# A first MLP whose context rows are computed in pieces between the experts' panels

### Which function is being tuned?

```python
x = first_block(...)          # ends in a mixture of 32 experts and a norm
# second block, layer 0 (retention), both streams
y, yc = retention_mixer(h, hc, ret_w_in[j], ret_w_o[j], ...)
x = layer_norm(ALPHA * x + g1 * y, ln_g[i, 0], ln_b[i, 0])
h = x * (1.0 + sc2) + sh2
x = layer_norm(ALPHA * x + g2 * sq_relu_mlp(h, mlp_w1[i], mlp_w2[i]), ln_g[i, 1], ln_b[i, 1])
ctx = layer_norm(ALPHA * ctx + g1c * yc, ln_g[i, 0], ln_b[i, 0])
hc = ctx * (1.0 + sc2c) + sh2c
ctx = layer_norm(ALPHA * ctx + g2c * sq_relu_mlp(hc, mlp_w1[i], mlp_w2[i]), ln_g[i, 1], ln_b[i, 1])
# layer 1 (neighbourhood attention over x and ctx), then an MLP on x alone

def sq_relu_mlp(h, w1, w2):   # 1024 -> 4096 -> 1024
    return jnp.square(jax.nn.relu(h @ w1)) @ w2
```

### What was edited?

The context's rows leave the first MLP (and its norm leaves retention's tail). Their MLP becomes 64 half-unit pieces, `hid` and `sum`, behind a `stat`, a `norm`, a `gate` and two `feat` pieces, all in the list of the context's pieces: 144 in place of 75. They are spread over the same 90 points and two last ones, so that some points hold two pieces. The first MLP's weights are read twice, once for the pieces and once for the latent rows. The first MLP runs on two tiles. Retention's casts on ScalarE and VectorE are put in another order, and the context half of the next stage's features is turned in the first MLP's last turn.

```diff
+    work += [("stat", 0, 0), ("norm", 0, 0), ("gate", 1, 0), ("feat", 1, 0), ("feat", 1, 1)]
+    work += [(kind, i, part) for i in range(8) for kind in ("hid", "sum") for part in range(4)]
     for kind, i, part in work:
-        weights = kind in ("q", "k", "v", "g", "out")
+        weights = kind in ("q", "k", "v", "g", "out", "hid", "sum")
...
     number = POINTS * TURNS
-    at = [None] * (number + 2)
-    for n, p in enumerate(pieces[:-2]):
-        at[n * (number - 3) // (len(pieces) - 3)] = p
-    at[number:] = pieces[-2:]
+    at = [[] for _ in range(number + 2)]
+    for n in range(len(pieces) - 2):
+        at[n * number // (len(pieces) - 2)].append(n)
+    for n in range(2):
+        at[number + n].append(len(pieces) - 2 + n)
...
# GpSimd: the loads
+                if h < 16 * RET_HEADS:
+                    w = a["units_b"][n]
+                else:
+                    w, first = a["panels_m0"][n // 2], first + n % 2 * UNIT
+                pool.dma_start(context_raw(h), w[:, first:first + HALF]).then_inc(cx_in[h % 3], 16)
...
# TensorE: the pieces (the same wait on cx_free ahead of a piece that opens a product)
-                opens = p.part % 2 == 0 if p.kind == "out" else p.kind == "feat" or p.part == 0
+                opens = p.part % 2 == 0 if p.kind in ("out", "hid", "sum") else p.kind == "feat" or p.part == 0
                 if opens and p.fills:
                     pe.wait_ge(cx_free, p.fills)
...
# TensorE: the first MLP
-                with turns(pe, 3, {lo_units: 8, hid_tiles: 8, out_tiles: 2 * tiles}) as i:
+                with turns(pe, 3 if context is None else 2, {lo_units: 8, hid_tiles: 8, out_tiles: 2 * tiles}) as i:
+                    turn()
+                if context is not None:
+                    turn(context)
-            mlp(4)
+            mlp(True, context_features)
...
# VectorE: what empties the new products
+                if p.kind == "hid" and p.part % 2:
+                    for u in range(2):
+                        b = tile(u)[:, 0:SEQ]
+                        m = ts(cq[:, u, :], b, 0.0, None, ALU.max)
+                        if u == 0:
+                            m.then_inc(cx_free, 1)
+                    c_step(m)
+                    c_step(tt(cq[:, :, :], cq[:, :, :], cq[:, :, :], ALU.mult))
+                    rows = slice(p.part - 1, p.part + 1)
+                    c_step(copy(crot_hi[:, rows, :], cq[:, :, :]))
+                    tt(crot_lo[:, rows, :], cq[:, :, :], crot_hi[:, rows, :], ALU.subtract).then_inc(cx_free, 1)
+                if p.kind == "sum" and p.part % 2:
+                    s = slice(256 * (p.part - 1), 256 * (p.part - 1) + 512)
+                    for t in range(XT):
+                        product = ctmp if p.part < 2 or p.head < 7 else gtmp[:, t, :]
+                        tt(product, tile(t)[:, :], cgate[:, s], ALU.mult).then_inc(cx_free, 1)
+                        dve.wait_ge(cx_free, p.fills + t + 1)
+                        c_step(tt(tok[:, XT + t, s], tok[:, XT + t, s], product, ALU.add))
```

More of the change, by code:

```diff
@@ L119, in context_unit @@
 def context_unit(h):
+    if h >= 16 * RET_HEADS:
+        i, at = divmod(h - 16 * RET_HEADS, 8)
+        first = 8 * (i // 2)
+        n = 2 * (i % 2) + at // 2 if at < 4 else 4 + 2 * (at // 2 - 2) + i % 2
+        return first + n, at % 2
     i, at = divmod(h, 16)
@@ L646, in program @@
         c_pieces, c_units, c_fills = context_pieces()
+        c_gated = [p.fills + 2 for p in c_pieces if p.kind == "gate"][-1]
         kept = [[p.fills + 2 for p in c_pieces if p.head == i and (p.kind, p.part) in (("k", 1), ("v", 3))]
@@ L749, in program @@
         csT = cWe
+        c_shift = cv.rearrange("p a b -> p (a b)")
         ctmp = carve(0, 512)
@@ L755, in banks_of @@
         def banks_of(p):
-            return bank[4:6] if p.kind == "out" and p.part >= 2 and p.head == RET_HEADS - 1 else cbank
+            return bank[4:6] if p.kind == "sum" and p.part >= 2 and p.head == 7 else cbank
         def context_raw(h):
@@ L792, in nat_upper @@
         def nat_upper(n):
+            if n == 0:
+                return w_hi[:, 0]
             if n >= 12 and n % 2:
@@ L985, in _ @@
                     pool.wait_ge(cx_used, h - 2)
-                pool.dma_start(context_raw(h), a["units_b"][n][:, half * HALF:half * HALF + HALF]).then_inc(cx_in[h % 3], 16)
-                i = h // 16
+                first = half * HALF
+                if h < 16 * RET_HEADS:
[3 more added lines that the diff above has]
+                pool.dma_start(context_raw(h), w[:, first:first + HALF]).then_inc(cx_in[h % 3], 16)
+                i = h // 16
+                if h == 16 * RET_HEADS + 2:
+                    pool.wait_ge(cx_free, c_gated)
+                    pool.dma_start(flat(cg), param_row(a["ln_g_2"][0, 0], D)).then_inc(ctx_in, 16)
+                    pool.dma_start(c_shift, param_row(a["ln_b_2"][0, 0], D)).then_inc(ctx_in, 16)
+                if h >= 16 * RET_HEADS:
+                    continue
                 if h % 16 == 7:
@@ L1146, in context, with context_piece @@
             def context(point):
-                last = at_point[point - 1] if point else None
+                for n in at_point[point]:
+                    context_piece(n)
+            def context_piece(n):
+                last = c_pieces[n - 1] if n else None
                 if last and (last.kind, last.part) == ("g", 3):
@@ L1153, in context @@
                     act.activation(cg[:, 1, :], cbank[1][:, :], ACT.Silu).then_inc(cx_free, 1)
-                coming = at_point[point + 1] if point + 1 < len(at_point) else None
+                coming = c_pieces[n + 1] if n + 1 < len(c_pieces) else None
                 if coming and coming.unit is not None:
@@ L1160, in context @@
                     act.copy(chi[:, h % 2, :], context_raw(h)).then_inc(cx_hi, 1)
-                if last and last.kind == "gate":
+                if last and (last.kind, last.head) == ("gate", 0):
                     c_asked.get()
@@ L1167, in context @@
                     c_answered.send(act.activation(cWe[:, :, :], cWe[:, :, :], ACT.Exp, scale=lgam[:, last.head + 4:last.head + 5]))
-                if last and last.kind == "mix":
+                if last and last.kind in ("mix", "stat"):
+                    tiles = slice(0, XT) if last.kind == "mix" else slice(XT, 2 * XT)
                     c_asked.get()
-                    c_answered.send(act.activation(std[:, 0:XT], mv[:, 0:XT, 1], ACT.Sqrt))
+                    c_answered.send(act.activation(std[:, tiles], mv[:, tiles, 1], ACT.Sqrt))
             y_panels, y_gates = Count(), Count()
@@ L1245, in _ @@
             upper(3)
+            upper(4)
             decays(0)
-            upper(4)
             values_out(0, 3)
@@ L1263, in _ @@
                 if more:
+                    upper(n + 2)
                     upper(n + 3)
@@ L1266, in _, with mlp_parts @@
                     upper(n + 5)
+                    upper(n + 6)
                     decays(i + 1)
-                    upper(n + 6)
                     values_out(i + 1, n + 5)
                     upper(n + 7)
+                if i == 0:
+                    root(2, 2)
             hi, rect, rect_others, rect_units = Count(), Count(), Count(), Count()
-            def mlp_parts(tiles):
-                at_slots, width = split_slots(tiles), tiles * P
+            def mlp_parts():
+                at_slots, width = split_slots(XT), XT * P
                 ahead = len(at_slots) - 1
@@ L1279, in upper @@
                     act.wait_ge(unit_in[n % 4], hi.dma(4))
-                    act.wait_ge(unit_done, hi.at(3 - len(at_slots)))
+                    if hi.turn is not None or hi.n > 1:
+                        act.wait_ge(unit_done, hi.at(3 - len(at_slots)))
                     act.copy(at_slots[n % len(at_slots)][0], units[:, n % 4]).then_inc(hi_ready, 1)
@@ L1305, in mlp_parts @@
                 asked_go.get()
[L1306 to L1317, removed]
+                upper(0)
+                upper(1)
+                root(2)
+                feature_values(0)
+                upper(2)
                 with turns(act, 3, {hi: 8, rect: 8, rect_others: 4, rect_units: 8}) as i:
@@ L1335, in probabilities @@
                                    accum_out=nden[:, t, h:h + 1]).then_inc(probs_ready, 1)
+            act.wait_ge(unit_done, hi.at(-1))
+            nat_unit(0)
+            asked.get()
+            act.wait_ge(hid_split, rect.at(2))
+            feature_values(1)
             root(2)
-            act.wait_ge(unit_done, hi.at(2))
-            nat_unit(0)
-            root(2, 2)
             feature_values(0)
-            feature_values(1)
             for n in range(1, 3):
@@ L1833, in context, with context_piece @@
             def context(point):
-                p = at_point[point]
-                if p is None:
+                for n in at_point[point]:
+                    context_piece(c_pieces[n])
+            def context_piece(p):
```

(186 more changed lines are left out.)

33 lines of the change are left out of this document (15 added, 18 removed).

### Where does the old version spend its time?

How to read it: one execution, slowest core, us unless ns; L and a number is a source line. 1 busy time by engine, 2 the same in 40 slices (tenths; PEclk the granted TensorE clock), 3 DMA queues, 4 the chain that set the end, 5 groups by cost and what they waited for, 6 DMA issues and landing times.

```text
span 2522.4 us, 41739 instructions
## 1 busy us (share of the span) xinstructions
PE 2348.6 (93%) x17364; PEld 1544.5 (61%) x17364; DVE 1328.0 (53%) x2620; ACT 578.3 (23%) x737; POOL 76.1 (3%) x129
## 2 busy tenths in 40 slices
PE   6998989999999999999999889979999989986998
PEld 5887743443444344434443577758888877765987
DVE  2456455433433443344334766667544576676876
ACT  0221121112121111111101334433212233332432
POOL 0000010000000000000000000000000000000000
PEclk9999989999999999999999999989999999998999
DMA  8778889999999999999999434433222212332651
GB/s 339 308 303 336 333 317 400 400 419 418 410 416 418 418 418 419 420 417 416 419 420 403 186 118 147 149 113 102 100 100 100 92 75 101 111 108 84 227 190 67
DMA packets 101733, 677.11 MB, mean 268 GB/s; under 512 B 11424, under 2 KB 12080, under 8 KB 26624
## 3 DMA queue, kind: packets, MB, share of 16 engines
q1 hardware_dynamic: 85904, 616.93, 61.9%
q0 software_dynamic: 15664, 57.77, 6.1%
HBM read 670.46 MB, written 4.19 MB: 267 GB/s over the span
## 4 chain that ended last, share of the span: by engine, by line
PE 79%; DVE 12%; DMA 5%; ACT 2%; issue 2%; SPq 0%; DVEq 0%; ACTq 0%
PE bank L261 24%; PE bank L2146 10%; PE bank L2127 9%; PE bank L1879 3%; DMA hT<-in_panels_e 3%; PE bank L1534 3%; PE bank L2013 2%; PE bank L1391 2%; PE bank L1864 2%; PE bank L1903 2%; PE bank L2223 2%; DMA ring<-in_units_a 2%; PE bank L1793 1%; PE bank L2002 1%; PE bank L2044 1%
## 5 line engine op out<-in xcount | busy, mean ns | idle before, releaser
L261 PE MATMUL bank<-hid,scratch 128*32 128x512 f32 x816 | 339.1, 594 | 0.0
L261 PE MATMUL bank<-hT,scratch 128*32 128x512 f32 x784 | 337.7, 598 | 0.0
L261 PE MATMUL bank<-rows,scratch 128*32 128x512 f32 x1112 | 173.5, 603 | 6.8 <-DMA hT<-in_panels_e 6.8
L261 PE MATMUL bank<-yacc,scratch 128*32 128x512 f32 x1128 | 174.4, 595 | 0.0
L261 PE MATMUL bank<-diag_gtmp,scratch 128*32 128x512 f32 x1128 | 173.3, 592 | 0.8 <-DMA hid<-in_panels_e 0.8
L261 PE MATMUL bank<-cst,scratch 128*32 128x512 f32 x1112 | 170.5, 593 | 2.3 <-DMA hT<-in_panels_e 2.1
L2912 DVE TENSOR_SCALAR scratch<-bank 128x512 f32<-128x512 f32 x32 | 22.1, 692 | 225.7 <-PE bank L261 225.7
L3431 DVE TENSOR_TENSOR w_lo<-ring,w_hi 128x2048 fp32r<-128x2048 f32 x46 | 105.4, 2291 | 67.6 <-ACT w_hi L1281 67.4
L1281 ACT CAST w_hi<-ring 128x2048 fp32r<-128x2048 f32 x48 | 91.2, 1902 | 158.2 <-PE bank L2146 144.7
L2127 PE MATMUL bank<-hT_hi,w_hi 128*128 128x512 f32 (+1 forms) x352 | 126.0, 358 | 0.8 <-ACT mtmp L1292 0.5
L2127 PE MATMUL bank<-hT_hi,w_lo 128*128 128x512 f32 (+1 forms) x352 | 125.1, 355 | 0.0
(11 more groups left out here) (642 smaller groups left out, 5438.4 us busy)
## 6 DMA issues: line engine op xcount, KB each, us to landing
hid<-in_panels_e SPq DMA_DIRECT2D x96, 1024.0 KB, 13.2
hT<-in_panels_e SPq DMA_DIRECT2D x94, 1024.0 KB, 14.1
ring<-in_units_a SPq DMA_DIRECT2D x88, 1024.0 KB, 7.2
ring<-in_panels_m SPq DMA_DIRECT2D x64, 1024.0 KB, 5.0
yacc<-in_panels_e SPq DMA_DIRECT2D x48, 1024.0 KB, 9.6
diag_gtmp<-in_panels_e SPq DMA_DIRECT2D x48, 1024.0 KB, 11.6
rows<-in_panels_e SPq DMA_DIRECT2D x47, 1024.0 KB, 10.5
cst<-in_panels_e SPq DMA_DIRECT2D x47, 1024.0 KB, 11.3
```

The costliest lines, as they stand in the source:

```text
L261: m = self.pe.matmul(b[s:s + STRIP, :], lhs(k)[:, s:s + STRIP], v, start=(first and k == 0), stop=(k == KT - 1))
```

### What were the times without the change?

| what | value |
|---|---|
| time, median of 3 runs | 2533.36 us (2521.98 to 2534.71) |
| profiled execution: its own time | 2524.14 us |
| profiled execution: span | 2522.4 us |
| TensorE busy | 2348.6 us (93%) |
| VectorE busy | 1328.0 us (53%) |
| ScalarE busy | 578.3 us (23%) |
| moved by DMA | 677.11 MB, mean 268 GB/s |
| chain that ended last | PE 79%, DVE 12%, DMA 5%, ACT 2%, issue 2% |

### What happened to the run time?

Slower: a run takes 4.9% more time than it did.

The changed kernel takes 2654.68 us (median of 4 runs, 2649.32 to 2661.57) against 2532.0 us for the kernel before on the same chip (4 runs, 2521.98 to 2534.71): a ratio of 1.0494, 95% interval 1.0477 to 1.0512, slower by 123 us. The profiled execution spans 2647.5 us, 125.1 us more than that of before.

A forecast was written before the change was run, and what follows sets the result against it. TensorE was taken to bound both the experts' stage and the first MLP. Gains of 169, 10 and 15 us against costs of 193 and 70 us gave about +70 us: 2600 us predicted, between 2535 and 2660.

The forecast's parts named there:

- What the first MLP gives back: First MLP, bound by TensorE: turns fall from 87.0 to 44.8 us, 4 x 42.2 = 169 us less; retention may add 15.
- What the moved work costs TensorE: Between the experts: `hid` and `sum` products come back as 185 us, plus some 8 us for transposes, gate and norm.
- The waits for panels: Experts' stage: of 35 us idle, some 10 us come back, since a longer turn loosens the DMA.
- The waits when one product follows another inside a point: Shared points between experts: TensorE waits until VectorE empties two banks, at some 28 product changes, 70 us as an estimate.
- the sum: Whole kernel: -169 + 193 - 10 - 15 + 70 = about +70 us.
- The other side, at 2505 us: VectorE empties banks during TensorE's remaining passes; retention and earlier context features give 40 us; faster by over 0.5%: chance 0.11.

### Why was the prediction right in its direction and its range, and too low in its size?

The main cause of the measured outcome: the moved work takes as much TensorE time between the experts (193.8 us) as the later stages become shorter by (183.8 us), so nothing was there to win, and putting two pieces into one point then makes TensorE wait inside the point, with a lower clock behind some of the waits. With only the list of points changed, so that no product opens in the point in which another ends, the kernel took 2566.25 us, 38 us over the kernel before on its chip (2528.18 us), where the change had cost 123 us: some 85 us of the loss are the list.

- **What the first MLP gives back**, forecast as 169 us, 42.2 us less for each of its four turns on two tiles in place of four, with 15 us for retention's other order and shorter tail: 184. Measured from the end of the experts on: 1118.4 to 934.6 us, 183.8. Right in sum; how much of it is the reordered casts was not measured by itself.
- **What the moved work costs TensorE**, forecast as 193 us from passes of like shape: in the kernel with the changed list, where the clock is what it was before (0.99), TensorE is busy 1208.57 against 1014.73 us in the experts' stage, 193.8 more. Right.
- **The waits for panels**, forecast to give some 10 us back: 9.7 us before, nothing after. Right; the weights read a second time cost nothing that shows here: the DMA share of the stage fell from 0.99 to 0.87, and TensorE's new waits are on VectorE.
- **The waits when one product follows another inside a point**, forecast as 28 x 2.5 = 70 us: 26 such places, and 26 waits of 79 us together. The mechanism was right and the size nearly so. (The count of pieces was a little off: the list has 148, not 144, and the list before 79, not 75; 56 points are shared, not 52.) The step counted VectorE's five operations on a `hid` product (2.7 us in the place looked at) but not that VectorE may still be at the experts' rows, nor that it makes the next piece's remainder (1.22 us) first; there TensorE stood for 5.16 us. The step also took all five for the emptying of the banks: only the first two read them (0.75 us there), and the signal to TensorE comes behind the fifth, 1.9 us later. What an earlier signal would give was not tried.
- **Two terms were missing from the sum**, and they are 47 of the 56 us by which it was too low. A point with two halves of one product makes TensorE wait too, for the second half's remainder: 25 us in the changed kernel, 42 us where all shared points hold such pairs. And behind some waits TensorE's clock was granted at 1.2 in place of 2.4 GHz: the same 8980 matmuls of the stage took 22 us longer than with the changed list. 79 + 25 + 22 = 126 us stand where the sum had 70.

With these the sum is -184 + 194 - 10 + 126 = 126 us, and the spans differ by 125.1 us. The terms come out of the same traces, so this says only that nothing large is left over. The forecast of 2600 us, with its range of 2535 to 2660 us, had the direction from the right step; that 2655 us still lies inside the range, 5 us from its end, is owed to the range's width and not to the sum.

The other side, at 2505 us, would have needed 40 us from retention, where the gain was what the sum had, and VectorE to empty the banks under the passes that remain. It could not: TensorE has no other work between the two pieces of a point, and executes in program order. The Trainium skill says so of matmuls, in "PSUM — Partial Sum Buffer", section "Engine vs sequencer instructions": they start and complete in program order, while the queues of VectorE and ScalarE are strict FIFO. The traces agree: on both sides of the 5.16 us, between a `hid` pass at 1606.18 us and a `sum` pass at 1611.62 us, the passes of TensorE and the operations of VectorE stand in the order of the program.

What is left with the better list, 38 us over the kernel before (2566.25 against 2528.18), is 194 - 186 = 8 us of work over gain (932.5 in place of 1118.4 us behind the experts) and 30 us of added idle time, mostly the waits for second halves. Splitting those halves a point ahead, on top of the better list, did not win them back (2576.58 us): the waits for second halves fell from 42.2 to 3.3 us, but the wait of the gather ahead of the next experts on VectorE rose from 21.9 to 59.4 us.

### What carries over to other kernels?

Work moved from one stage into another that the same engine bounds is paid again in full; it can win only what it finds idle there, here 43 us of 1057 at most, of which 10 came back. When small pieces are put between other work, two of which the second waits until another engine is done with the first belong in different places, with the other work between them: that alone was worth some 85 us here, without a change in any instruction. And a wait of TensorE can cost more than its length, since the passes behind it may run at half the clock; but an engine that prepares ahead in program order can carry its own late input into work that was on time before.

### What did the hardware show that was not expected?

The granted clock fell behind some waits of TensorE of 2.43 to 2.70 us, and behind others of the same length it did not: it was 0.51 from 1688.69 us on, after 2.43 us, and 1.00 from 1303.62 us on, after 2.43 us too. So the length of a wait did not tell here whether the clock would fall. Nor did it always fall at once. After one wait of 2.68 us the first `sum` passes still stepped at 0.23 to 0.34 us, and those from 569.10 us on at 0.43 us; after 5.16 us the slow passes came at once. In the places looked at the clock was back within the same piece or in the experts' products that follow. The Trainium skill, in "TensorE: Matmul & The Clock Gate", section "Wait — 56ns, not 53.3ns?", gives 426.7 ns from start to start of 512 columns cold and 215.7 ns warm. The slow steps in this trace agree (0.42 to 0.43 us); the fast ones here are 0.227 us (21.79 us for 96 passes), a little longer than the page has it, and the trace decides.
